# The combining stage of a mixture-of-experts layer: sums on TensorE for every second tile, an unrolled loop, six tiles in flight

### What does this kernel compute?

```python
def layer_norm(x, g, b):
    mu = jnp.mean(x, -1, keepdims=True)
    xc = x - mu
    var = jnp.mean(xc * xc, -1, keepdims=True)
    return xc * lax.rsqrt(var + LN_EPS) * g + b
...
    # one layer, DEPTH = 1
    hm = x * (1.0 + sc1) + sh1
    y = gdn_mixer(hm, ...)
    x = layer_norm(alpha * x + (1.0 + gt1) * y, ln1_g, ln1_b)
    hf = x * (1.0 + sc2) + sh2
    y = hier_moe(hf, ...)          # top 2 of 32 experts per token
    x = layer_norm(alpha * x + (1.0 + gt2) * y, ln2_g, ln2_b)
...
    # end of hier_moe: each token's two expert rows, weighted
    contrib = yb[dest] * gate.reshape(-1)[order][:, None]
    return jnp.zeros((N, D)).at[tok].add(contrib)
```

### Which lines change?

The depth of the load buffers goes from four to six and that of `o` from two to three; all loops are written out, and indices and gates are read in place by a fixed offset. For even tiles ScalarE makes two diagonal matrices from the identity and the two gates, and TensorE sums x, the first and the second expert tile in PSUM, by six matmuls of 512 columns in float32; the statistics and the normalisation read PSUM. For odd tiles the sum stays as it was. Row b is added by VectorE for even tiles and by GpSimd for odd ones. SyncE issues the stores. GpSimd no longer waits for the rows g and b before its first gather. VectorE takes the statistics of t + 2 before it multiplies tile t, and makes the shift of t + 2 after it.

The removed lines are those of the kernel above; of the added ones this is the core.

```diff
-DEEP = 4
+DEEP = 6
+OUTS = 3
...
+        ident = sb("ident6", [P, P])
+        y = [many(f"y6_{c}", [P, D], DEEP) for c in range(2)]
+        xt = many("xt6", [P, D], DEEP)
+        diag = many("diag6", [P, 2, P], 2)
+        res = many("res6", [P, D], 2)
         stats = sb("stats6", [P, 2, 6])
...
+        o = many("o6", [P, D], OUTS)
+        acc = [ps(f"acc6_{i}", [P, 2, QW]) for i in range(2)]
...
+        out_stored = [sem(f"out_stored6_{i}") for i in range(OUTS)]
...
+        gate = lambda t, c: gates[:, c * NT + t:c * NT + t + 1]
...
+        def on_pe(t):
+            return t % 2 == 0
+        def nth(t):
+            return t // 2 + 1
+        def arrived(t):
+            return 16 * (t // DEEP + 1)
+        def summed(t):
+            return acc[t // 2 % 2][:].rearrange("p b n -> p (b n)") if on_pe(t) else res[t // 2 % 2][:]
...
+            def load_x(t):
+                if t >= DEEP:
+                    sp.wait_ge(summed_pe if on_pe(t - DEEP) else x_added, nth(t - DEEP))
+                sp.dma_start(xt[t % DEEP][:], x_v[t]).then_inc(x_loaded[t % DEEP], 16)
+            def store(t):
+                sp.wait_ge(b_done_dve if on_pe(t) else b_done_pool, nth(t))
+                sp.dma_start(out_v[t], o[t % OUTS][:]).then_inc(out_stored[t % OUTS], 16)
+            load_x(0)
+            load_x(1)
             sp.dma_start(g_row[:], ln2_g.to_broadcast([P, D])).then_inc(vec_loaded, 16)
...
+            for t in range(2, DEEP):
+                load_x(t)
+            for t in range(NT):
+                if t + DEEP < NT:
+                    load_x(t + DEEP)
+                store(t)
+            for i in range(OUTS):
+                sp.wait_ge(out_stored[i], 16 * ((NT - 1 - i) // OUTS + 1))
...
-            pool.wait_ge(consts, 2)
+            nc.gpsimd.memset(ident[:], 0.0).then_inc(consts, 1)
+            pool.wait_ge(consts, 3)
+            nc.gpsimd.affine_select(out=ident[:], in_=ident[:], compare_op=ALU.not_equal, fill=1.0, base=0,
+                                    pattern=[[-1, P]], channel_multiplier=1).then_inc(ident_made, 1)
             pool.wait_ge(rows_loaded, 32)
-            pool.wait_ge(vec_loaded, 32)
...
+            def gather(t):
+                if t >= DEEP:
+                    pool.wait_ge(summed_pe if on_pe(t - DEEP) else second_added, nth(t - DEEP))
                 for c in range(2):
-                    nc.gpsimd.tensor_copy(index[c][j][:], rows[:, bass.ds(t + c * NT, 1)]).then_inc(idx_copied, 1)
-                nc.gpsimd.tensor_copy(gate[j][:].rearrange("p (c a) -> p c a", a=1),
...
-                pool.wait_ge(idx_copied, 2 * t + 2 + PRIME)
...
+                    nc.gpsimd.indirect_dma_start(y[c][t % DEEP][:], None, y_rows,
+                                                 bass.IndirectOffsetOnAxis(ap=rows[:, c * NT + t:c * NT + t + 1].bitcast(U32), axis=0)
+                                                 ).then_inc(y_gathered[c][t % DEEP], 16)
+            def inverse_std(t):
+                pool.wait_ge(aggr_done, t + 1)
+                if t >= 2:
+                    pool.wait_ge(normed, t - 1)
+                nc.gpsimd.tensor_tensor(rstd[t % 2][:], mean_var[t % 2][:, 1:2], eps[:], ALU.add).then_inc(var_eps, 1)
+                pool.wait_ge(var_eps, t + 1)
+                nc.gpsimd.tensor_tensor(rstd[t % 2][:], rstd[t % 2][:], half_neg[:], ALU.pow).then_inc(rstd_done, 1)
+            def add_row(t):
+                pool.wait_ge(vec_loaded, 32)
+                pool.wait_ge(g_done, t + 1)
+                nc.gpsimd.tensor_tensor(o[t % OUTS][:], o[t % OUTS][:], b_row[:], ALU.add).then_inc(b_done_pool, 1)
+            for t in range(DEEP):
+                gather(t)
+            inverse_std(0)
+            for t in range(NT):
+                if t + 1 < NT:
+                    inverse_std(t + 1)
+                if t + DEEP < NT:
+                    gather(t + DEEP)
+                if not on_pe(t):
+                    add_row(t)
...
-            act.wait_ge(out_stored[1], stored(NT - 1, 1))
+            act.wait_ge(ident_made, 1)
+            def weigh(t):
+                if on_pe(t):
+                    if t >= 4:
+                        act.wait_ge(summed_pe, nth(t - 4))
+                    for c in range(2):
+                        last = nc.scalar.activation(diag[t // 2 % 2][:, c, :], ident[:], ACT.Copy, scale=gate(t, c))
+                    last.then_inc(diag_made, 1)
+                else:
+                    act.wait_ge(y_gathered[0][t % DEEP], arrived(t))
+                    nc.scalar.activation(y[0][t % DEEP][:], y[0][t % DEEP][:], ACT.Copy, scale=gate(t, 0)).then_inc(first_scaled, 1)
+            def normalise(t):
+                act.wait_ge(shift_done, t + 1)
+                if t >= OUTS:
+                    act.wait_ge(out_stored[t % OUTS], 16 * (t // OUTS))
+                nc.scalar.activation(o[t % OUTS][:], summed(t), ACT.Identity, bias=shift[t % 2][:], scale=rstd[t % 2][:]).then_inc(normed, 1)
+            weigh(0)
+            weigh(2)
+            weigh(1)
+            normalise(0)
+            for t in range(1, NT):
+                if t + 3 < NT and on_pe(t + 3):
+                    weigh(t + 3)
+                if t + 1 < NT and not on_pe(t + 1):
+                    weigh(t + 1)
+                normalise(t)
...
+            dve.wait_ge(rows_loaded, 32)
+            def statistics(t):
+                if on_pe(t):
+                    dve.wait_ge(summed_pe, nth(t))
+                else:
+                    dve.wait_ge(first_scaled, nth(t))
+                    dve.wait_ge(y_gathered[1][t % DEEP], arrived(t))
+                    if t >= 4:
+                        dve.wait_ge(normed, t - 3)
+                    nc.vector.scalar_tensor_tensor(summed(t), y[1][t % DEEP][:], gate(t, 1), y[0][t % DEEP][:], ALU.mult, ALU.add).then_inc(second_added, 1)
+                    dve.wait_ge(x_loaded[t % DEEP], arrived(t))
+                    dve.wait_ge(second_added, nth(t))
+                    nc.vector.tensor_tensor(summed(t), summed(t), xt[t % DEEP][:], ALU.add).then_inc(x_added, 1)
+                    dve.wait_ge(x_added, nth(t))
+                if t >= 1:
+                    dve.wait_ge(aggr_done, t)
+                for h in range(2):
+                    nc.vector.bn_stats(stats[:, h, :], summed(t)[:, h * QW:(h + 1) * QW]).then_inc(stat_done, 1)
+                dve.wait_ge(stat_done, 2 * t + 2)
+                if t >= 2:
+                    dve.wait_ge(shift_done, t - 1)
+                nc.vector.bn_aggr(mean_var[t % 2][:], stats[:]).then_inc(aggr_done, 1)
+            def shifted(t):
+                dve.wait_ge(rstd_done, t + 1)
+                if t >= 1:
+                    dve.wait_ge(shift_done, t)
+                nc.vector.tensor_scalar(shift_m[:], mean_var[t % 2][:, 0:1], rstd[t % 2][:], None, ALU.mult).then_inc(mean_scaled, 1)
+                dve.wait_ge(mean_scaled, t + 1)
+                if t >= 2:
+                    dve.wait_ge(normed, t - 1)
+                nc.vector.tensor_scalar(shift[t % 2][:], shift_m[:], -1.0, None, ALU.mult).then_inc(shift_done, 1)
+            def scale_rows(t):
+                dve.wait_ge(normed, t + 1)
+                nc.vector.tensor_tensor(o[t % OUTS][:], o[t % OUTS][:], g_row[:], ALU.mult).then_inc(g_done, 1)
+                if on_pe(t):
+                    dve.wait_ge(g_done, t + 1)
+                    nc.vector.tensor_tensor(o[t % OUTS][:], o[t % OUTS][:], b_row[:], ALU.add).then_inc(b_done_dve, 1)
+            statistics(0)
+            shifted(0)
+            statistics(1)
+            shifted(1)
+            for t in range(NT):
+                if t + 2 < NT:
+                    statistics(t + 2)
+                scale_rows(t)
+                if t + 2 < NT:
+                    shifted(t + 2)
+        @block.tensor
+        def _(pe):
+            pe.wait_ge(ident_made, 1)
+            for t in range(0, NT, 2):
+                pe.wait_ge(x_loaded[t % DEEP], arrived(t))
+                pe.wait_ge(diag_made, nth(t))
+                if t >= 4:
+                    pe.wait_ge(normed, t - 3)
+                d = diag[t // 2 % 2]
+                out_t = acc[t // 2 % 2]
                 for h in range(2):
+                    cols = slice(h * QW, (h + 1) * QW)
+                    nc.tensor.matmul(out_t[:, h, :], ident[:], xt[t % DEEP][:, cols], start=True, stop=False)
+                for c in range(2):
+                    pe.wait_ge(y_gathered[c][t % DEEP], arrived(t))
+                    for h in range(2):
+                        cols = slice(h * QW, (h + 1) * QW)
+                        last = nc.tensor.matmul(out_t[:, h, :], d[:, c, :], y[c][t % DEEP][:, cols], start=False, stop=(c == 1))
+                last.then_inc(summed_pe, 1)
```

(77 more changed lines are left out.)

### What did one profiled run look like?

The page is one execution under the profiler, slowest core; times in us unless marked ns, Lnnn a source line. Parts: engine busy times, 40 slices in busy tenths (PEclk is TensorE's granted clock), DMA queues, the critical chain, the costliest instruction groups (busy, mean ns, idle before and its releaser), DMA issues. The chain is left out here.

```text
span 2810.1 us, 43279 instructions
## 1 busy us (share of the span) xinstructions
PE 2397.1 (85%) x13174; PEld 2005.0 (71%) x13175; DVE 1739.1 (62%) x2943; ACT 1063.3 (38%) x1801; POOL 1239.4 (44%) x1773
## 2 busy tenths in 40 slices
PE   6668879999999999999969992699999999999700
PEld 3457768888888888888747881588888888888600
DVE  1556666666666666666648776454486665665357
ACT  3333333333333333333211110444476664664222
POOL 1344434544444444344415552443365644355166
PEclk9789999999999999999989995799999999999955
DMA  8633445333343333532364441866698978788485
GB/s 346 221 102 126 164 141 211 127 125 141 142 175 123 109 142 140 203 141 104 124 234 136 149 157 39 297 257 239 239 362 336 377 273 295 252 317 320 180 287 206
DMA packets 250817, 566.01 MB, mean 201 GB/s; under 512 B 54956, under 2 KB 105396, under 8 KB 241332
## 3 DMA queue, kind: packets, MB, share of 16 engines
q1 hardware_dynamic: 226212, 479.95, 47.1%
q0 software_dynamic: 11808, 43.00, 4.5%
q10 hardware_dynamic: 12656, 41.33, 3.6%
HBM read 446.32 MB, written 117.88 MB: 201 GB/s over the span
## 5 line engine op out<-in xcount | busy, mean ns | idle before, releaser
L1264 PE MATMUL handed_pa<-handed_hm,handed_w_hi 128*128 128x512 f32 x2016 | 698.8, 416 | 17.9 <-POOL handed_w_lo L793 10.2
L1264 PE MATMUL handed_pa<-handed_hm,handed_w_lo 128*128 128x512 f32 x1008 | 419.0, 416 | 0.0
L2120 POOL TENSOR_TENSOR expert_down_lo<-expert_raw,expert_down_hi 128x1024 fp32r<-128x1024 f32 x128 | 329.4, 2606 | 202.9 <-ACT expert_down_hi L2156 202.9
L1264 PEld LDWEIGHTS handed_pa<-handed_hm,handed_w_hi 128*128 128x128 f32 x2016 | 361.1, 192 | 66.9 <-issue 11.7
L2213 DVE TENSOR_TENSOR expert_up_lo<-expert_raw,expert_up_hi 128x1024 fp32r<-128x1024 f32 x256 | 325.3, 1339 | 14.2 <-ACT expert_up_hi L2156 13.3
L2156 ACT CAST expert_up_hi<-expert_raw 128x1024 fp32r<-128x1024 f32 x256 | 246.8, 1061 | 53.1 <-DMA expert_raw<-in_w_up 53.1
L1006 DVE SCALAR_TENSOR_TENSOR delta_conv_acc<-delta_conv_in,handed_conv_all,delta_conv_acc 128x512 f32<-128x512 f32 x288 | 218.3, 758 | 19.3 <-ACT delta_conv_acc L890 19.1
L1264 PEld LDWEIGHTS handed_pa<-handed_hm,handed_w_lo 128*128 128x128 f32 x1008 | 193.3, 192 | 28.8
L769 POOL TENSOR_SCALAR delta_base_t<-delta_base_l 32x256 f32<-32x256 f32 x32 | 25.2, 787 | 367.3 <-DMA delta_base_l<-low_rows 367.3
L1292 PE MATMUL delta_b<-delta_inv,delta_lower 128*128 128x128 f32 x768 | 124.0, 285 | 56.0 <-DVE delta_inv L1041 56.0
L2308 PE MATMUL expert_p_gate<-expert_up_hi,expert_x_hi 128*128 128x512 f32 x384 | 155.5, 405 | 12.1 <-DVE expert_x_lo L2219 9.9
(11 more groups left out here) (344 smaller groups left out, 5474.3 us busy)
## 6 DMA issues: line engine op xcount, KB each, us to landing
expert_raw<-in_w_gate SPq DMA_DIRECT2D x128, 512.0 KB, 7.0
expert_raw<-in_w_up SPq DMA_DIRECT2D x128, 512.0 KB, 8.4
expert_raw<-in_w_down SPq DMA_DIRECT2D x64, 1024.0 KB, 9.1
handed_w_hi<-w_split SPq DMA_DIRECT2D x24, 2048.0 KB, 8.0
handed_w_lo<-w_split SPq DMA_DIRECT2D x24, 2048.0 KB, 13.2
y_rows<-expert_y_out ACTq DMA_DIRECT2D x50, 512.0 KB, 6.7
handed_w_raw<-in_w_in SPq DMA_DIRECT2D x128, 128.0 KB, 2.5
w_split<-handed_w_hi SPq DMA_DIRECT2D x8, 2048.0 KB, 7.6
```

What stands on the lines that cost most here:

```text
L1264: last = nc.tensor.matmul(bank_of(c, i)[:], w[i % 2][:, k, c, :], hm[:, (i // KT) % 2, (0, 1, 0)[part], k, :], start=(n == 0), stop=(n == ...
L2120: nc.gpsimd.tensor_tensor(lo, raw[i][:, j, :], hi.bitcast(F32), ALU.subtract).then_inc(lo_made[i], 1)
```

### How fast was the old version?

| what | value |
|---|---|
| median time of the runs | 2811.59 us |
| profiled execution: its time / its span | 2811.71 us / 2810.1 us |
| last store of expert rows issued | at 2659.81 us |
| first instruction of the combining phase | at 2667.72 us |
| first gather / first weighted sum on VectorE | at 2676.96 / 2683.64 us |
| multiply by row g of tiles 12, 13, 14, 15 | at 2781.98, 2790.58, 2799.18, 2800.57 us |
| VectorE, mean of one: weighted sum, + x, one of two statistics, row g | 1279, 1469, 685, 1347 ns |
| GpSimd, mean of one: gather issue, row b, deviation (two steps) | 1108, 2621, 186 + 568 ns |
| ScalarE, mean of one: scaling, normalising | 1147, 1240 ns |
| busy in 2670 to 2810.1: PE, VectorE, ScalarE, GpSimd | 0, 92.9, 38.1, 95.8 us |

### What did the forecast say?

The prediction took VectorE's wait for GpSimd's row add and deviation to bound the combining phase. Savings of 4 us in the steady part, 3 us at the start and 3 to 4 us at the end sum to 11 us: 2801 us, range 2793 to 2808.

### Did it help?

Change in run time: -0.4%.

The changed kernel takes 2799.58 us (median of five runs, 2798.41 to 2801.36), against 2811.16 us of the kernel before in the same session: a ratio of 0.996, 95% interval 0.9946 to 0.9975, 11.6 us less. The profiled execution took 2800.47 us, with a span of 2798.8 us. Here are the first rows of its page: the busy times of the whole span.

What follows compares the result with a forecast made beforehand.

Steps and rivals of the forecast that it cites:

- The steady pace: Combining phase, middle tiles: VectorE waits for GpSimd's row add and deviation; 13.6 us per pair against 14.2, 4 us over seven pairs.
- The start: Start of the combining phase: no wait for the two rows, twelve gathers before the first deviation, 2686.7 against 2689.45: 3 us.
- twelve gather issues: GpSimd at the phase's start: 1.25 us each from about 2671, ahead of its first deviation at 2686.7 us.
- The end: Tiles 12 to 14 of the combining phase: the two engines' adds no longer stretch each other, 3 to 4 us saved.
- distances of 8.6 us between multiplies: Tiles 12 to 14 before the change: 8.6 us each, as the two engines' adds stretched each other; claimed to go.
- Transfers and TensorE hidden: Combining phase: transfers, 6 us per tile at a share near 1, and TensorE's matmuls, 7 us per pair, set no pace.
- The six products of a pair: TensorE's sums for even tiles: six matmuls at 0.60 us, 1.2 at half clock, 7 us per pair, hidden.
- The price of 2.5 us per product at the low clock: Way to slower: TensorE needs 15 us per pair, even tiles wait; with late first tile 2818 us; chance of slower 0.06.

### Why the predicted total held, and which two terms did not

The forecast was 2801 us, 2793 to 2808; measured were 2799.58 us, 11.6 us faster than before. The main cause lies in how VectorE and GpSimd wait for each other in the combining phase. Of the 11.3 us between the two profiled spans 3.6 us come from the steady pace and 5.0 us from the end of the phase, where the adds of the two engines no longer run into each other; 1.7 us come from the start, and 1.0 us lies ahead of the phase and is scatter.

The pace is set by a round trip between VectorE and GpSimd, and the change shortens it from 14.2 to 13.62 us per pair of tiles. Before, GpSimd's queue was full, 7.1 us per tile with a deviation, three copies, two gathers and an add of 2.55 us, and VectorE waited for it once per tile; now it adds for every second tile only. It could do so because TensorE's sums made room on VectorE for half of the row adds. With the sums alone put back on VectorE the kernel took 2820.3 us (16.3 us per pair), with the row adds alone put back on GpSimd 2813.9 us (15.2 us per pair); both parts are needed, and each is worth more than the whole gain. No run put back the written-out loops, the missing copies or VectorE's new order by themselves, so what each of these is worth stays open.

- **The steady pace, forecast 13.6 us per pair and 4 us in all: right, with two small errors that cancelled.** It was summed up from the queue orders: after an odd tile's multiply, VectorE waits for GpSimd's row add and deviation. The trace shows that wait at 3.3 us, the pair at 13.62 us, and 3.6 us won over six pairs. The forecast had no wait in the even iteration, where its shift was put at 0.3 us; there VectorE waits 0.46 us more, and the sums and statistics, 0.2 us shorter in each iteration than forecast, made up for it. When GpSimd's order alone was changed so that the deviation comes first, the pair fell to 11.4 us and the kernel to 2788.9 us. So the unrolled kernel still had 10.7 to 12.4 us in that one wait (by its median, or by the gain over the kernel before measured beside it); the cut in VectorE's work (1739 to 1712 us busy) came back only in part, because the wait took its place.
- **The start, forecast 3 us: the size was luck, and the step failed.** The forecast had twelve gather issues on GpSimd set the first deviation, at 2686.7 us of the span (its own terms, twelve times 1.25 us from 2671, give 2686.0). It came at 2686.8 us, but GpSimd was done with the issues at 2683.9 and then waited 2.9 us for the first tile's statistics. With the load buffers put back to four, and so eight issues instead of twelve, the first deviation came 18.5 us after the phase's first instruction, against 18.4 us in the kernel with twelve issues and two output tiles, and GpSimd waited 6.4 us for the statistics. What sets it is the first tile's data and TensorE: the first gathered rows came 9.0 us after their issue, while the loads of x and of the two rows were under way, and the first tile's four products with gathered rows then took 6.8 us, nearly all at half clock. From the phase's first instruction the deviation moved from 21.7 to 20.0 us, 1.7 us. The start is the same in the kernel with all row adds on GpSimd, with four load buffers and with two output tiles; in their traces the clock rose earlier within these products, which took 5.3 to 5.4 us, and the first deviation came after 18.2 to 18.5 us. So what the start gives differs from execution to execution, 1.7 to 3.6 us, with TensorE's clock. In the kernel before with the early gathers alone, the phase got 2.5 us shorter for 4.8 us of earlier issue, and took 2809.2 us.
- **The end, forecast 3 to 4 us: too low, 5.0 us.** The cause was right: before, once there were no gathers left to issue, GpSimd's row adds ran beside VectorE's adds and both stretched, to 3.3 and 3.2 us (rows in the last section). The forecast counted the distances of 8.6 us between multiplies, of which there were two, and left out the last one: before, VectorE's last multiply ran beside GpSimd's add of the tile before and took 3.3 us, and now 1.2 us, so the last row add starts 1.4 us behind the start of that multiply instead of 3.4 us. From tile 13's multiply to the end of the span it was 19.5 us before and 14.9 us after. It was 14.9 us too with TensorE's sums put back on VectorE, and 15.8 us with all row adds on GpSimd, and in both no row add was stretched. So most of the end comes neither from TensorE nor from the split of the row adds, but from something that these two kept. VectorE's new order fits: GpSimd's row add now falls into VectorE's wait behind its multiply. That is argued; no run changed this order alone.
- **Transfers and TensorE hidden: right for the steady pace, and not for the first tile.** The transfers moved 290 GB/s at a share of 0.84, and 363 GB/s at 0.97 once the wait was gone. A float32 product of 512 columns was put at 0.60 us, 1.2 at half clock, from the transposes; it takes 0.85 and 1.7 us, shown in the last section. The six products of a pair were put at 7 us, the price at half clock; they take 7.8 us at a granted clock of 0.70, and at half clock it would be 10.2 us, still less than the pair. The price of 2.5 us per product at the low clock, by which the kernel would have become slower, did not come.

By these two traces the errors of the start (1.3 us) and of the end (1.5 us) cancelled, so the total is nearer than its parts.

Two things in the list of changes gave nothing that these runs can tell: with four tiles in flight instead of six it took 2800.5 us, with two output tiles instead of three 2800.9 us.

### What carries over to other kernels?

Before costing work that moves off an engine, write down the order of each queue around it and follow one round trip between them: here the place of one 2.3 us add and of the deviations in GpSimd's queue was worth about as much as the whole change. When an engine's busy time falls and the kernel's time does not, look at where that engine now stands idle and at the engine that releases it: if the releaser does other work first, put that work behind what is being waited for. Deeper buffers are worth nothing until the wait that they remove is the one that ends last.

### What did the hardware show?

GpSimd's operations and VectorE's operations with two inputs in SBUF stretch each other. In the changed kernel the two steps of the deviation take 0.18 and 0.57 us while VectorE waits, and 0.57 and 1.56 us while it multiplies and adds rows; with the deviations made first, the first step reaches 1.16 us and the multiply 1.58 instead of 1.17 us. By the Trainium skill, "SBUF — State Buffer", Who interferes with whom, a VectorE instruction with two inputs in SBUF contends with a GpSimd instruction that reads SBUF, as its second input comes through the read interface that the two share, and the shared ports are an exclusive lock. This trace agrees: the second step, a power, starts at 2737.07, VectorE's row add runs from 2736.98 to 2738.20, and the power ends at 2738.63, 0.43 us behind it. The end of the phase before the change shows it at full size (start us, us, engine, line, operation):

```profile
2783.11 1.28 DVE L2508 SCALAR_TENSOR_TENSOR combine_res<-combine_y,combine_gate,combine_y 128x1024 f32<-128x1024 f32 x1
2783.27 3.32 POOL L2438 TENSOR_TENSOR combine_o<-combine_o,combine_b_row 128x1024 f32<-128x1024 f32 x1 [1.65 <-DVE combine_o L2500]
...
2784.49 3.18 DVE L2511 TENSOR_TENSOR combine_res<-combine_res,combine_xt 128x1024 f32<-128x1024 f32 x1
...
2800.48 2.34 POOL L2438 TENSOR_TENSOR combine_o<-combine_o,combine_b_row 128x1024 f32<-128x1024 f32 x1 [1.65 <-DVE combine_o L2500]
2800.57 3.32 DVE L2500 TENSOR_TENSOR combine_o<-combine_o,combine_g_row 128x1024 f32<-128x1024 f32 x1 [0.17 <-ACT combine_o L2473]
```

They read like turns taken. GpSimd's add ends 2.2 us after VectorE's weighted sum (2784.39 to 2786.59), and VectorE's add of x, 1.23 us elsewhere, ends 1.1 us after GpSimd's (2787.67). The last multiply ends 1.1 us after the row add that started just ahead of it (2802.82 to 2803.89).

A float32 product of 512 columns is two instructions in the trace. The first tile's four products with gathered rows are the stretch in the first row, those of tile 2 the second row (the stretch and its length; busy us and number of instructions of TensorE, of its weight loads, of VectorE, ScalarE and GpSimd; granted clock; share and GB/s of the transfers).

```profile
2678.30:2684.40 6.10, 6.10 (x7) 2.50 (x8) 0.00 (x0) 1.01 (x1) 4.35 (x5) 0.50 1.03 412
2687.80:2691.20 3.40, 3.40 (x8) 1.56 (x9) 3.23 (x5) 1.79 (x3) 0.00 (x0) 1.00 1.03 410
```

At a granted clock of 1.00 (2.4 GHz) eight instructions, four products, take 3.40 us, 0.85 each; at 0.50 (1.2 GHz) the four need 6.76 us, 1.69 each, the last instruction in part at the full clock. TensorE had been idle for 14.1 us, then worked for 3.4 us and was idle for 3.5 us before these products began at 2678.29, and it was given the full clock at about 2684.4, near their end. In the middle of the phase, from 2720 to 2760, the granted clock was 0.74. By the Trainium skill, "FP8 and Floating Point Precision", TensorE Precision Notes, a true float32 product makes four passes through the array; an estimate from that, 4 x 512 columns at 2.4 GHz, is 0.853 us, and the trace agrees.
